# Differential attention: the two maps combined by one VectorE operation with a ratio per query, GpSimd's scaling dropped

### What does this kernel compute?

```python
def block(qi):
    s = jnp.einsum('bqhmd,bkhmd->bhmqk', qi, k) * scale
    p = jax.nn.softmax(s, axis=-1)
    a = p[:, :, 0] - lam * p[:, :, 1]
    return jnp.einsum('bhqk,bkhv->bqhv', a, v)
o = lax.map(block, qb)                      # 4 heads, 512 queries, value width 128
o = rms_norm(o, g_subln) * (1.0 - lambda_init)     # EPS = 1e-6
```

### What does the change do?

GpSimd's loop is dropped. VectorE makes `ratio` = lam * z0 / z1 and keeps 1/z0 of every pass in its own columns. One operation forms e0 + ratio * e1, the combined map times z0. The factor 1/z0 is applied after the product with the values: as a scale in ScalarE's squares for the norm, and as a second factor in VectorE's norm. GpSimd now waits only for its own two clearings before it goes on.

```diff
-        rz = col(88, 2)
+        ratio = col(88)
+        rz = col(318, 32).rearrange("p (z q m) -> p z q m", z=H, m=2)
...
                 act_link(act, nc.scalar.activation(oh[:, 0:P], ps[:, 6, q * P:(q + 1) * P], ACT.Square,
-                                     accum_out=oss[:, q:q + 1]))
+                                     scale=rz[:, h, q, 0:1], accum_out=oss[:, q:q + 1]))
...
-            for i in range(H * NT):
-                pool.wait_ge(sem("pr_scales"), i + 1)
-                e1 = ex[:, i % 2, 1, :]
-                nc.gpsimd.tensor_scalar(e1, e1, rz[:, 1:2], None, ALU.mult).then_inc(sem("map1_scaled"), 1)
-
+            pool.wait_ge(sem("cleared"), CLEARED["qz"])
...
             def scales(i):
 
+                h, q = divmod(i, NT)
+                z = zsum[:, 2 * (i % 2):2 * (i % 2) + 2]
                 dve.wait_ge(sem("exps"), 2 * i + 2)
-                if i >= 1:
-                    dve.wait_ge(sem("map1_scaled"), i)
-                link(nc.vector.reciprocal(rz, zsum[:, 2 * (i % 2):2 * (i % 2) + 2]))
-                nc.vector.tensor_tensor(rz[:, 1:2], rz[:, 1:2], lam, ALU.mult).then_inc(sem("pr_scales"), 1)
+                link(nc.vector.reciprocal(rz[:, h, q, :], z))
+                link(nc.vector.scalar_tensor_tensor(out=ratio, in0=z[:, 0:1], scalar=lam, in1=rz[:, h, q, 1:2], op0=ALU.mult, op1=ALU.mult))
 
             def combine(i):
 
-                dve.wait_ge(sem("map1_scaled"), i + 1)
-                nc.vector.scalar_tensor_tensor(out=ex[:, i % 2, 0, :], in0=ex[:, i % 2, 0, :], scalar=rz[:, 0:1],
-                                               in1=ex[:, i % 2, 1, :], op0=ALU.mult, op1=ALU.add).then_inc(sem("weights"), 1)
+                nc.vector.scalar_tensor_tensor(out=ex[:, i % 2, 0, :], in0=ex[:, i % 2, 1, :], scalar=ratio,
+                                               in1=ex[:, i % 2, 0, :], op0=ALU.mult, op1=ALU.add).then_inc(sem("weights"), 1)
                 dve.wait_ge(sem("weights"), i + 1)
...
-                    nc.vector.tensor_scalar(oz(q), ps[:, 6, q * P:(q + 1) * P], orstd[:, q:q + 1], None, ALU.mult)\
+                    nc.vector.tensor_scalar(oz(q), ps[:, 6, q * P:(q + 1) * P], orstd[:, q:q + 1], rz[:, h, q, 0:1], ALU.mult, ALU.mult)\
```

### Where does the old version spend its time?

One profiled execution on the slowest core, in us unless ns is written; L12 is line 12 of the kernel. 1 busy time (PEld: TensorE's weight loads), 2 busy tenths in 40 slices (PEclk: granted clock), 3 DMA queues, 4 the chain that ended last, 5 costly groups with the idle time before them and its releaser, 6 DMA issues.

```text
span 1647.0 us, 16408 instructions
## 1 busy us (share of the span) xinstructions
PE 1405.7 (85%) x6423; PEld 782.0 (47%) x6423; DVE 610.0 (37%) x913; ACT 261.9 (16%) x553; POOL 204.4 (12%) x285
## 2 busy tenths in 40 slices
PE   2999998889278788787887839999999899999998
PEld 0545455544245444444444424445445376874443
DVE  1200225623333232332332360137777365332831
ACT  2110014511000000000000031132324412111001
POOL 0000004330221111111111110000001032200000
PEclk9999999989589999999999969999999999999999
DMA  8756120002269999999999761111111100002100
GB/s 355 301 242 243 64 102 0 1 9 90 80 262 426 425 426 427 425 426 426 426 426 427 318 264 51 51 57 51 47 52 51 52 1 29 23 1 102 51 13 38
DMA packets 31061, 298.99 MB, mean 182 GB/s; under 512 B 8845, under 2 KB 9541, under 8 KB 13222
## 3 DMA queue, kind: packets, MB, share of 16 engines
q1 hardware_dynamic: 19296, 274.74, 40.5%
q0 software_dynamic: 6368, 12.81, 2.1%
q10 hardware_dynamic: 5350, 10.81, 1.8%
HBM read 294.58 MB, written 13.18 MB: 187 GB/s over the span
## 4 chain that ended last, share of the span: by engine, by line
PE 60%; DMA 20%; DVE 11%; ACT 3%; issue 3%; POOL 2%; SPq 0%; POOLq 0%; DVEq 0%; ACTq 0%
DMA ring<-in_w_up 18%; PE ps L1225 10%; PE ps L1298 10%; PE ps L1203 3%; PE ps L1562 3%; PE ps L1303 3%; PE ps L1113 3%; PE ps L1079 3%; PE ps L1397 3%; PE ps L1057 2%; DVE arena L1892 2%; POOL arena L541 2%; PE ps L1534 1%; PE ps L1348 1%; PE ps L1020 1%
## 5 line engine op out<-in xcount | busy, mean ns | idle before, releaser
L1225 PE MATMUL ps<-ring,arena 128*64 128x256 f32 x2048 | 253.7, 411 | 61.0 <-DMA ring<-in_w_up 60.1
L1225 PEld LDWEIGHTS ps<-ring,arena 128*64 128x64 f32 x2048 | 164.0, 149 | 163.1 <-issue 106.9
L1298 PE MATMUL ps<-arena,ring 128*128 128x512 f32 x512 | 222.9, 593 | 1.6 <-ACT arena L865 1.6
L1298 PEld LDWEIGHTS ps<-arena,ring 128*128 128x128 f32 x512 | 97.4, 190 | 124.0 <-issue 122.0
L1237 PE MATMUL ps<-ring,arena 128*64 128x512 f32 x512 | 116.9, 597 | 25.3 <-issue 25.3
L837 ACT ACTIVATE arena<-ps 128x256 f32<-128x256 f32 x32 | 12.3, 384 | 490.5 <-PE ps L1225 490.5
L600 POOL DMA_INDIRECT experts_results<-arena x34 | 34.3, 1008 | 383.6 <-DVE arena L1817 383.0
L1802 DVE TENSOR_SCALAR arena<-arena 128x256 f32<-128x256 f32 x32 | 9.5, 296 | 193.1 <-ACT arena L837 193.1
L1237 PEld LDWEIGHTS ps<-ring,arena 128*64 128x64 f32 x512 | 40.4, 137 | 81.2 <-issue 81.2
L1817 DVE TENSOR_TENSOR arena<-ps,arena 128x512 f32<-128x512 f32 x32 | 22.1, 692 | 122.9 <-PE ps L1237 122.9
L1892 DVE RECIPROCAL arena<-arena 128x512 f32<-128x512 f32 x20 | 67.1, 3353 | 0.7
(11 more groups left out here) (350 smaller groups left out, 1864.8 us busy)
## 6 DMA issues: line engine op xcount, KB each, us to landing
ring<-in_w_gate SPq DMA_DIRECT2D x32, 2048.0 KB, 20.9
ring<-in_w_up SPq DMA_DIRECT2D x32, 2048.0 KB, 22.5
ring<-in_w_down SPq DMA_DIRECT2D x32, 2048.0 KB, 22.4
ring<-in_w_in SPq DMA_DIRECT2D x16, 2048.0 KB, 7.9
ring<-in_w_ada SPq DMA_DIRECT2D x12, 2048.0 KB, 15.8
ring<-in_w_out SPq DMA_DIRECT2D x4, 2048.0 KB, 8.2
arena<-experts_results POOLq DMA_DIRECT2D x4, 1024.0 KB, 8.1
arena<-in_x ACTq DMA_DIRECT2D x2, 1024.0 KB, 23.0
```

The costliest lines, as they stand in the source:

```text
L1225: mm = pe.matmul(ps[64 * c:64 * c + 64, b, 0:256], xeT[:, u, k % 4, 64 * (k // 4):64 * (k // 4) + 64], w[:, k, 256 * c:256 * c + 256], sta ...
L1298: mm = pe.matmul(bank(b), w[:, k, c * P:(c + 1) * P], h3T[:, k, :], start=k == 0, stop=k == KD - 1)
```

### How long did it take before?

| | |
|---|---|
| time, median of 3 | 1647.96 us (1646.91 to 1649.83) |
| profiled execution, its own time | 1648.69 us |
| its span in the trace | 1647.0 us |
| busy share of the span: TensorE, VectorE, ScalarE, GpSimd | 85%, 37%, 16%, 12% |
| chain that ended last: TensorE, DMA, VectorE, ScalarE, GpSimd | 60%, 20%, 11%, 3%, 2% |
| GpSimd's scaling, line 541 | 16 times, 35.3 us busy |
| VectorE's combination, line 1669 | 16 times, 16.3 us busy, 37.4 us idle before it |

### What was expected?

The prediction took the loop to be bound by VectorE's and GpSimd's chain, 5.47 us a pass, and by TensorE afterwards. Gains of 7.7 + 2.2 + 1.5 = 11.4 us gave 1636.5 us, range 1631 to 1642.

### What happened to the run time?

The edit saved 0.98% of the run time.

The changed kernel took 1633.95 us (median of 4 executions, 1633.14 to 1634.77) against 1648.41 us for the kernel before (4 executions): a ratio of 0.9902, 95% interval 0.9886 to 0.9917, or 14.5 us less. Its profiled execution took 1633.67 us with a span of 1631.9 us.

What follows compares the result with a forecast made beforehand.

Steps and rivals of the forecast that it cites:

- TensorE then sets the pass: Attention loop: without GpSimd's 2.21 us the chain's rest is 3.26 us a pass, so TensorE holds the pass instead.
- the loop: Attention loop's 64 us stretch: of TensorE's 10.6 us idle time, 7.5 to 8 us gained, entered as 7.7.
- the filling of the pipeline: Loop's start, while the pipeline fills: the first combination comes 2.2 us earlier.
- the loop's end: Last 20 us of the loop, mean granted clock 0.69: 1.5 us gained of a possible 4 or so.
- the waits for the norm of the finished head remain: TensorE's attending products waited 5.7 us for the norm; some 3 in the stretch read were to stay.
- The mechanism named, the clock: At the loop's end, a TensorE kept busier up to there may hold its clock longer, counted as 1.5 us.
- The danger that was named: Denser loop: clock falls, some 13 us of TensorE work takes twice as long, about 1650 us; same 0.03, slower 0.03.

### Why the time fell, and by more than forecast

**The main cause is the wait for GpSimd in VectorE's order.** VectorE's combination of the two maps waited in each of the 16 passes for GpSimd's 2.20 us of scaling, and the maxima of the pass after next stood behind the combination. That chain took 5.47 us a pass; TensorE's own work is 4.65 us. The changed kernel runs at 4.65 us with TensorE busy without a gap, at 1633.95 us against 1648.41. With GpSimd's operation put back on spare data, released as before but awaited by nobody, it took 1634.66 us; with one more line, in which the combination waits for it, 1654.6 us. So it is the wait, not GpSimd's work and not the new arithmetic.

**That TensorE then sets the pass** was forecast, and holds. The sharpest evidence is the kernel before with GpSimd scaling only half of the columns: the operation took 1.24 us, the pass 4.64 us, and the kernel 1634.41 us, within 0.5 us of the kernel without GpSimd.

**The direction and the place were right; the sum was 3 us short.** It had three terms, the loop, the filling of the pipeline and the loop's end: 7.7 + 2.2 + 1.5 = 11.4 us, against a measured 14.5. Between the first scores and the output projection the traces show 14.2 us, and each term was off:

- *The loop, forecast 7.5 to 8 us from a stretch between its third transposes and its last scores, gave 7.1 there* (62.4 to 55.3 us). That this is close is luck: two errors nearly cancel. The step that failed is that "the waits for the norm of the finished head remain", counted as 3 of the 10.6 us that TensorE stood idle in the 64 us read (262 to 326 us). They were 4.3 us of them, and most of that went: over the whole loop 5.7 us of idle TensorE before the attending products became 1.1. VectorE's norm stands behind the maxima of pass i+2, and these behind the combination, so the norm too was late because of GpSimd. Before, in pass 5, the combination ended at 277.23 us, the second maximum at 279.08, and TensorE, which had finished its transposes, waited 1.91 us. Now it waits 0.36 us there; with the one wait for GpSimd put back it was 1.9 us again at each of the three norms. In the other direction the forecast counted the transposes' waits for ScalarE's copy, 2.5 us of the 10.6, as gained, without a reason. They grew, over the whole loop from 3.7 to 5.2 us: the copy follows ScalarE's four squares for the norm, which now take 0.367 us each instead of 0.277. By passes of the stretch, those in which the transposes had waited for the combination gave 4.6 us, the two with a norm 3.1, and the two with the longer copy lost 0.6.
- *The two passes ahead of that stretch had no term and gave 1.9 us* (from the first to the third transposes 11.2 to 9.3 us): GpSimd had bound these passes like the others. The half clock in them, from 251.7 to 254.5 us, is worth 0.2 of it, as with TensorE's waits filled they took 10.95 us.
- *The filling of the pipeline, forecast 2.2 us, gave 1.2* (12.8 to 11.6 us from the first scores to the first transposes). The first combination did come 2.2 us sooner after the first scores (9.53 instead of 11.72 us). But TensorE makes the third scores ahead of the first transposes, and these ended at 247.85 us; the transposes could not use more.
- *The end of the loop, forecast 1.5 us, gave 4.0* (22.9 to 18.9 us from the last scores to the output projection). The mechanism named, the clock, is worth 2.1 of them: in the kernel before with TensorE's waits filled by extra products the end ran at a granted clock of 0.98 and took 20.8 us. The other 1.9 us were missing from the sum. 1.2 of them lie at the third wait for a norm: from the last scores to the attending products behind it both kernels with GpSimd's scaling took 4.2 us, the changed one 3.0. The last 0.7 us lie behind that, where GpSimd's last two scalings, one behind the other, bind as soon as TensorE isn't slow. In the trace before, TensorE at half speed stood in the chain and hid them.

The pass that the first point reads, transposes and attending products in TensorE's order of time, in the kernel before:

```profile
277.51 0.85 PE L1144 MATMUL ps<-arena 128*128 128x128 f32 x6 [0.83 <-ACT arena L467]
280.26 1.58 PE L1153 MATMUL ps<-arena 128*128 128x128 f32 x12 [1.91 <-DVE arena L1678]
```

and in the changed one:

```profile
272.44 0.85 PE L1141 MATMUL ps<-arena 128*128 128x128 f32 x6 [1.20 <-ACT arena L468]
273.65 1.58 PE L1150 MATMUL ps<-arena 128*128 128x128 f32 x12 [0.36 <-DVE arena L1674]
```

**The clock is the smaller part.** In the kernel before, with the clock held at 1.00 in the loop by the extra products, the attention part shrank by 2.2 of 14.2 us (109.3 to 107.0), and the whole time by 0.8 us, which is within the uncertainty (ratio 0.9995, 0.9985 to 1.0004). I had expected that run at 1643 to 1645 us: the half clock seen between 251.7 and 254.5 us and at the loop's end looked like 4 to 5 us of loss, but most of it lay in the shadow of the chain by GpSimd.

**The danger that was named**, a clock that falls inside the denser loop, did not come: a granted clock of 1.00 over the 65 us of the loop. Why it held is not shown. The kernel with the one wait, with TensorE idle 1.9 us before each norm, lost it three times; but with GpSimd scaling half of the columns the loop was as dense (TensorE busy 63.37 of 68 us, 93% as in the changed kernel), and the clock still fell once, behind a wait of 0.88 us. There TensorE's work up to the next transposes took 5.66 instead of 4.00 us: in that kernel the danger came, at 1.7 us where the forecast had set 13 us against the gain.

### What carries over to other kernels?

Where a short helper operation on another engine stands between two operations of an engine that works in order, everything behind the second one pays for it, here the maxima and the norm as well. So trace what stands behind the wait, not only the wait's own idle time. Work out how far the next limit is away before moving work: 0.8 us a pass was all that TensorE left, and a GpSimd operation of 1.24 us instead of 2.20 did as well. Read what an idle or slow stretch is worth from what binds once it is gone; half clock in a stretch that waits for another engine costs less than its length says, and where TensorE set the pass it showed in the pass in full.

### What did the runs show of the hardware?

- GpSimd's scaling of 128x768 float32 took 2.20 us while VectorE waited for it. Put back on spare data that nobody awaits, it started 0.06 us behind VectorE's combination of two SBUF operands and took 3.03 us; that combination took 1.02 us in both cases. 3.03 - 2.20 = 0.83 us is most of the combination. The Trainium skill, page "SBUF — State Buffer", section "Who interferes with whom", says that a VectorE operation with two SBUF inputs and a GpSimd one that reads SBUF contend, and that the later of them waits for the first to end. The trace agrees: the combination ran from 259.63 to 260.65 us, and GpSimd's operation ended 2.07 us after that, nearly its whole 2.20.
- The clock fell in a loop in which TensorE was the busiest engine. In the kernel before, a stretch of 9 us at the loop's end had it at half (0.50); in the 5.4 us ahead TensorE was busy for 2.69. The two windows (start and end, length, busy us of PE, PE's weight loads, DVE, ACT and POOL with their instructions, granted clock, DMA share, GB/s):

```profile
327.40:336.40 9.00, 7.82 (x34) 7.19 (x34) 2.52 (x5) 1.70 (x4) 4.41 (x2) 0.50 0.01 2
322.00:327.40 5.40, 2.69 (x13) 1.55 (x11) 3.95 (x9) 4.15 (x14) 1.35 (x1) 0.94 0.00 0
```

- The kernel before was uneven: beside the runs of the experiments its 32 executions lay between 1647.2 and 1653.4 us, those over 1652 us at a mean granted clock of 0.943 to 0.947, those under 1648 us at 0.948 to 0.954. The four of the changed kernel lay within 1.7 us. The longer executions thus had the lower clock; in which stretch of the program they lost it no trace shows.
- A factor per query in place of a constant has its price: ScalarE's squares of 128x128 went from 0.277 to 0.367 us when their scale came from SBUF. The Trainium skill, page "ScalarE: Activation LUTs", section "What ACT_TABLE_LOAD costs", gives about 93 ns for each such operand; the trace shows 0.09 us. VectorE's norm of 128x128 went from 0.342 to 0.401 us with its second factor.
